# Odd layer, block behind the delta-rule scan: centred values from one product with I minus ones/64, two pairs in turn, sample tokens as one batch

**Profiler page.** One profiled execution on the slowest core, in us unless ns is written; L12 is line 12 of the kernel. 1 busy time (PEld: TensorE's weight loads), 2 busy tenths in 40 slices (PEclk: granted clock), 3 DMA queues, 4 the chain that ended last, 5 costly groups with the idle time before them and its releaser, 6 DMA issues. The chain is left out here.

```text
span 3695.7 us, 60384 instructions
## 1 busy us (share of the span) xinstructions
PE 3485.9 (94%) x25902; PEld 3273.8 (89%) x25902; DVE 1539.7 (42%) x2513; ACT 1129.0 (31%) x2105; POOL 610.3 (17%) x717
## 2 busy tenths in 40 slices
PE   8899979999999999998899995987999999999998
PEld 8898769989999999995698884866998999999997
DVE  6335464344332332335226666555334332232233
ACT  6223263223220221225435521544223321121123
POOL 1100112002110110121312375422100110010012
PEclk9999989999999999998899997998999999999999
DMA  6422311202111111115646676953200111111111
GB/s 227 109 60 64 108 28 48 79 18 47 46 46 46 46 46 46 46 35 155 227 142 216 212 202 149 248 137 88 86 29 24 46 46 50 45 49 47 46 41 65
DMA packets 457384, 323.08 MB, mean 87 GB/s; under 512 B 105134, under 2 KB 435214, under 8 KB 453870
## 3 DMA queue, kind: packets, MB, share of 16 engines
q1 hardware_dynamic: 402874, 280.72, 26.3%
q10 hardware_dynamic: 43876, 18.99, 2.0%
q0 software_dynamic: 10368, 19.51, 1.6%
HBM read 232.29 MB, written 86.96 MB: 86 GB/s over the span
## 5 line engine op out<-in xcount | busy, mean ns | idle before, releaser
L83 PE MATMUL ps<-am_y,am_wh 128*128 128x352 f32 x4944 | 1182.1, 322 | 12.4 <-PEq L2576 12.4
L83 PE MATMUL ps<-am_h,am_wh 128*128 128x352 f32 x3648 | 884.2, 324 | 1.2 <-DVE am_h L1415 1.2
L83 PEld LDWEIGHTS ps<-am_y,am_wh 128*128 128x128 f32 x4944 | 855.6, 188 | 14.7 <-issue 13.4
L83 PE MATMUL ps<-am_y,am_wl 128*128 128x352 f32 x2472 | 792.2, 320 | 0.0
L83 PEld LDWEIGHTS ps<-am_h,am_wh 128*128 128x128 f32 x3648 | 636.6, 188 | 4.2 <-DVE am_h L1415 1.4
L83 PE MATMUL ps<-am_h,am_wl 128*128 128x352 f32 x1824 | 588.6, 323 | 0.0
L83 PEld LDWEIGHTS ps<-am_y,am_wl 128*128 128x128 f32 x2472 | 463.9, 188 | 0.0
L83 PEld LDWEIGHTS ps<-am_h,am_wl 128*128 128x128 f32 x1824 | 342.7, 188 | 0.0
L1503 POOL TENSOR_TENSOR am_silu<-am_silu,rs 128x352 f32<-128x352 f32 x132 | 126.5, 960 | 1229.6 <-ACT am_silu L1359 1229.6
L1085 DVE TENSOR_TENSOR x<-ps,x 128x352 f32<-128x352 f32 x240 | 125.9, 525 | 461.8 <-PE ps L83 456.6
L83 PE MATMUL ps<-rw_parts,rw_wh 128*128 128x352 f32 (+1 forms) x1152 | 289.1, 333 | 18.9 <-PEq L2558 13.0
(11 more groups left out here) (328 smaller groups left out, 4628.3 us busy)
## 6 DMA issues: line engine op xcount, KB each, us to landing
am_w<-in_ffn_w SPq DMA_DIRECT2D x120, 512.0 KB, 3.8
rw_ra_d<-tb_rk SPq DMA_DIRECT2D x8, 1056.0 KB, 8.2
rw_kbt_d<-tb_gk SPq DMA_DIRECT2D x8, 1056.0 KB, 4.0
rw_gg_d<-tb_gk SPq DMA_DIRECT2D x8, 1056.0 KB, 6.5
fr_w<-in_xa_wk SPq DMA_DIRECT2D x8, 1024.0 KB, 5.5
fr_w<-in_xa_wv SPq DMA_DIRECT2D x8, 1024.0 KB, 5.3
am_w<-in_xa_wq SPq DMA_DIRECT2D x16, 512.0 KB, 3.8
am_w<-in_xa_wo SPq DMA_DIRECT2D x16, 512.0 KB, 3.8
```

Source lines behind the costliest of these rows:

```text
L83: mm = nc.tensor.matmul(out, l, part, start=start and n == 0, stop=stop and n == 2)
```

**Old kernel.**

- median of 3 runs: 3695.01 us (3693.85 to 3695.46)
- the profiled execution: 3697.57 us, span in the trace 3695.7 us
- mean granted TensorE clock: 0.971 of full speed
- TensorE busy, whole span: 3485.9 us (94%)
- VectorE, ScalarE, GpSimd busy: 1539.7, 1129.0, 610.3 us
- first and last work of the block: 2468.8 us and 2540.1 us

**Reference program.**

```python
RW_HD, RW_HEADS, RW_LN_EPS = 64, 16, 64e-5
...
    S, y = wkv7_scan(S0, r, decay, k, v, -kk, kk * a)
    mean = jnp.mean(y, axis=-1, keepdims=True)
    var = jnp.mean(jnp.square(y - mean), axis=-1, keepdims=True)
    y = ((y - mean) * lax.rsqrt(var + RW_LN_EPS)).reshape(B, T, D) * ln_w + ln_b
    y = y + (jnp.sum(r * k * r_k.astype(f32), axis=-1, keepdims=True) * v).reshape(B, T, D)
    out = (y.astype(h.dtype) * g) @ wo
```

**Patch.** The mean is no longer summed and taken off in two steps: a matrix `centre`, I minus ones/64 within each head, is made once, and one product with it puts the centred prompt values of a pair into two PSUM banks of 512 tokens; two pairs take turns on four banks. ScalarE squares from PSUM, and VectorE's scaling reads PSUM and writes y. The product for pair p+2 waits until pair p has been scaled. The 32 sample tokens of all 8 pairs are handled as one batch of 256 columns in two further banks, with their bonus and gate brought in by eight DMAs of their own, and five VectorE instructions behind the first pair (`sample`). The wait for bonus and gate stands before the shift instead of before the scaling.

```diff
--- before.py
+++ after.py
@@ -2422,19 +2422,26 @@
                 substitute(pool, nc.gpsimd, 1, share, per, n // (C - 1), n % (C - 1))
 
 
-def delta_post(nc, ps, a, y, bonus_d, g_d, pairones, cols, weights, parts):
+def delta_post(nc, ps, a, y, bonus_d, g_d, pairones, ident, cols, weights, parts):
 
 
     with ExitStack() as ctx:
         sb = lambda s, *shape: ctx.enter_context(nc.sbuf_tensor(f"do_{s}", [P, *shape], F32))
         sem = lambda s: ctx.enter_context(semaphore(nc, f"do_{s}"))
-        inp, sq, rs, eps = sb("in", 2, 2, TOK), sb("sq", 2, TOK), sb("rs", 2, TOK), sb("eps", 1)
-        tile_in = [sem("in0"), sem("in1")]
-        eps_set, means, centred, squares, sums, logs, scales, scaled, shifted, gated, highs, lows = (
-            sem(s) for s in ("eps_set", "means", "centred", "squares", "sums", "logs", "scales", "scaled", "shifted",
+        inp, sq, rs, eps = sb("in", 2, 2, SEQ), sb("sq", 2, SEQ), sb("rs", 2, SEQ), sb("eps", 1)
+        new_in, new_sq, new_rs = sb("new_in", 2, PAIRS, DEC), sb("new_sq", PAIRS * DEC), sb("new_rs", PAIRS * DEC)
+        centre = sb("centre", P)
+        tile_in, new_landed = [sem("in0"), sem("in1")], sem("new_landed")
+        eps_set, centre_set, centred, squares, sums, logs, scales, scaled, shifted, gated, highs, lows = (
+            sem(s) for s in ("eps_set", "centre_set", "centred", "squares", "sums", "logs", "scales", "scaled", "shifted",
                              "gated", "highs", "lows"))
+        new_centred, new_squares, new_sums, new_logs, new_scales, new_done = (
+            sem(f"new_{s}") for s in ("centred", "squares", "sums", "logs", "scales", "done"))
         block = ctx.enter_context(nc.Block())
-        n = PAIRS
+        n, HALF = PAIRS, SEQ // 2
+        new = y[:, :, SEQ:TOK]
+        by_pair = lambda t: t.rearrange("p (k t) -> p k t", k=PAIRS)
+        two_banks = lambda at: ps[:, at:at + 2, :].rearrange("p b t -> p (b t)")
 
         @block.sync
         def _(sp):
@@ -2444,10 +2451,16 @@
                 for j, src in enumerate((bonus_d, g_d)):
                     for s in range(2):
                         head = p // 2 * 4 + 2 * s + p % 2
-                        sp.dma_start(inp[s * HD:(s + 1) * HD, p % 2, j], src[head * HD:(head + 1) * HD, :])\
+                        sp.dma_start(inp[s * HD:(s + 1) * HD, p % 2, j], src[head * HD:(head + 1) * HD, 0:SEQ])\
                             .then_inc(tile_in[p % 2], 16)
                 if p < 2:
                     weights.load(sp, p)
+                if p == 1:
+                    for j, src in enumerate((bonus_d, g_d)):
+                        heads = src[:, SEQ:TOK].rearrange("(q s e d) t -> s e d q t", s=2, e=2, d=HD)
+                        for s in range(2):
+                            for e in range(2):
+                                sp.dma_start(new_in[s * HD:(s + 1) * HD, j, e::2], heads[s, e]).then_inc(new_landed, 16)
 
         @block.gpsimd
         def _(pool):
@@ -2455,24 +2468,30 @@
             for p in range(n):
                 pool.wait_ge(tile_in[p % 2], 64 * (p // 2 + 1))
                 pool.wait_ge(shifted, p + 1)
-                nc.gpsimd.tensor_tensor(y[:, p, :], y[:, p, :], inp[:, p % 2, 1], ALU.mult).then_inc(gated, 1)
+                nc.gpsimd.tensor_tensor(y[:, p, 0:SEQ], y[:, p, 0:SEQ], inp[:, p % 2, 1], ALU.mult).then_inc(gated, 1)
 
         @block.tensor
         def _(pe):
+            pe.wait_ge(centre_set, 1)
+            nc.tensor.matmul(ps[:, 6, 0:PAIRS * DEC], centre[:], new, start=True, stop=True).then_inc(new_centred, 1)
             for p in range(n + 1):
                 if p < n:
-                    if p >= 1:
-                        pe.wait_ge(centred, p)
-                    for b in range(BLOCKS):
-                        mm = nc.tensor.matmul(ps[:, b, 0:BLK], pairones[:], y[:, p, b * BLK:(b + 1) * BLK],
+                    if p >= 2:
+                        pe.wait_ge(scaled, p - 1)
+                    for i in range(2):
+                        mm = nc.tensor.matmul(ps[:, 2 * (p % 2) + i, :], centre[:], y[:, p, i * HALF:(i + 1) * HALF],
                                               start=True, stop=True)
-                    mm.then_inc(means, 1)
-                if p >= 1:
+                    mm.then_inc(centred, 1)
+                if p == 0:
+                    pe.wait_ge(new_squares, 1)
+                    nc.tensor.matmul(ps[:, 7, 0:PAIRS * DEC], pairones[:], new_sq[:], start=True, stop=True)\
+                        .then_inc(new_sums, 1)
+                else:
                     pe.wait_ge(squares, p)
                     if p >= 2:
                         pe.wait_ge(logs, p - 1)
-                    for b in range(BLOCKS):
-                        mm = nc.tensor.matmul(ps[:, 3 + b, 0:BLK], pairones[:], sq[:, (p - 1) % 2, b * BLK:(b + 1) * BLK],
+                    for i in range(2):
+                        mm = nc.tensor.matmul(ps[:, 4 + i, :], pairones[:], sq[:, (p - 1) % 2, i * HALF:(i + 1) * HALF],
                                               start=True, stop=True)
                     mm.then_inc(sums, 1)
 
@@ -2485,21 +2504,28 @@
                 act.wait_ge(centred, p + 1)
                 if p >= 2:
                     act.wait_ge(sums, p - 1)
-                nc.scalar.activation(sq[:, p % 2], y[:, p, :], ACT.Square).then_inc(squares, 1)
+                nc.scalar.activation(sq[:, p % 2], two_banks(2 * (p % 2)), ACT.Square).then_inc(squares, 1)
 
             def high(p):
+                if p == 0:
+                    act.wait_ge(new_done, 5)
                 act.wait_ge(gated, p + 1)
                 nc.scalar.activation(parts[0][:, p], y[:, p], ACT.Copy).then_inc(highs, 1)
 
+            act.wait_ge(new_centred, 1)
+            nc.scalar.activation(new_sq[:], ps[:, 6, 0:PAIRS * DEC], ACT.Square).then_inc(new_squares, 1)
             square(0)
+            act.wait_ge(new_sums, 1)
+            nc.scalar.activation(new_rs[:], ps[:, 7, 0:PAIRS * DEC], ACT.Ln, bias=eps[:], scale=1.0 / HD).then_inc(new_logs, 1)
+            act.wait_ge(new_logs, 1)
+            nc.scalar.activation(new_rs[:], new_rs[:], ACT.Exp, scale=-0.5).then_inc(new_scales, 1)
             for p in range(n):
                 if p + 1 < n:
                     square(p + 1)
                 act.wait_ge(sums, p + 1)
                 if p >= 2:
                     act.wait_ge(scaled, p - 1)
-                nc.scalar.activation(by_block(rs[:, p % 2]), blocks_of(ps, 3), ACT.Ln, bias=eps[:], scale=1.0 / HD)\
-                    .then_inc(logs, 1)
+                nc.scalar.activation(rs[:, p % 2], two_banks(4), ACT.Ln, bias=eps[:], scale=1.0 / HD).then_inc(logs, 1)
                 act.wait_ge(logs, p + 1)
                 nc.scalar.activation(rs[:, p % 2], rs[:, p % 2], ACT.Exp, scale=-0.5).then_inc(scales, 1)
                 if p < 2:
@@ -2511,31 +2537,41 @@
 
         @block.vector
         def _(dve):
-            def centre(p):
-                dve.wait_ge(means, p + 1)
-                nc.vector.scalar_tensor_tensor(out=by_block(y[:, p, :]), in0=blocks_of(ps, 0), scalar=-1.0 / HD,
-                                               in1=by_block(y[:, p, :]), op0=ALU.mult, op1=ALU.add)\
-                    .then_inc(centred, 1)
-
             def low(p):
                 dve.wait_ge(highs, p + 1)
                 nc.vector.tensor_tensor(parts[1][:, p], y[:, p], whole(parts[0][:, p]), ALU.subtract).then_inc(lows, 1)
 
-            centre(0)
+            def sample():
+
+                gain, shift = (cols[:, j].rearrange("p (k o) -> p k o", o=1).broadcast_to([P, PAIRS, DEC]) for j in range(2))
+                dve.wait_ge(new_scales, 1)
+                nc.vector.tensor_tensor(new, by_pair(ps[:, 6, 0:PAIRS * DEC]), by_pair(new_rs[:]), ALU.mult).then_inc(new_done, 1)
+                dve.wait_ge(new_done, 1)
+                nc.vector.tensor_tensor(new, new, gain, ALU.mult).then_inc(new_done, 1)
+                dve.wait_ge(new_done, 2)
+                nc.vector.tensor_tensor(new, new, shift, ALU.add).then_inc(new_done, 1)
+                dve.wait_ge(new_done, 3)
+                dve.wait_ge(new_landed, 128)
+                nc.vector.tensor_tensor(new, new, new_in[:, 0], ALU.add).then_inc(new_done, 1)
+                dve.wait_ge(new_done, 4)
+                nc.vector.tensor_tensor(new, new, new_in[:, 1], ALU.mult).then_inc(new_done, 1)
+
+            nc.vector.scalar_tensor_tensor(out=centre[:], in0=pairones[:], scalar=-1.0 / HD, in1=ident[:], op0=ALU.mult,
+                                           op1=ALU.add).then_inc(centre_set, 1)
             for p in range(n):
-                if p + 1 < n:
-                    centre(p + 1)
+                dve.wait_ge(scales, p + 1)
+                nc.vector.scalar_tensor_tensor(out=y[:, p, 0:SEQ], in0=two_banks(2 * (p % 2)), scalar=cols[:, 0, p:p + 1],
+                                               in1=rs[:, p % 2], op0=ALU.mult, op1=ALU.mult).then_inc(scaled, 1)
```

(19 more changed lines are left out.)

**Outcome.** Change in run time: +0.26%.

The changed kernel took 3709.17 us in the median of 5 runs (3700.81 to 3711.74), the kernel before 3695.46 us (3693.85 to 3704.91). The ratio is 1.0026, 95% interval 1.0015 to 1.0036, which is about 10 us of 3695. The profiled execution took 3709.17 us with a span of 3707.4 us, 11.7 us more than before; the mean granted clock is 0.968 (0.971 before).

What follows compares the result with a forecast made beforehand. The prediction took the block to be bound by one ring of waits, not an engine. Five periods +1 us, front -1, restart at the lower clock +1 to +2: about +2 on 3695, 3697 us, 8 in 10 between 3689 and 3708.

Steps and rivals of the forecast that it cites:

- the ring: Per pair, scaling, next pair's product, sums, Ln and Exp follow in turn: about 7.3 us at full clock, against 7.14 before.
- The clock: TensorE's clock: a restart at the lower clock after over 4 us idle at the block's start, +1 to +2 us.
- the five steady periods: Five middle periods from scaling to scaling, about 7.3 us each at full clock, together +1 us.
- the strongest way to slower: TensorE's clock falls in every 3.6 us gap: up to 3.4 us more, five times, 3714 us; slower by over 0.2%: 0.25.
- The front: Block start: sums need no VectorE step, -1 us; sample loads move pair 1's scaling from 2488.9 to about 2490.
- The loads for the sample tokens: Eight loads issued behind the second weight tile, ending near 2484.6, landing near 2488, while sample steps hold VectorE in order.
- The end: Close of the block: last pair without a product ahead, as before, and an unchanged tail.
- The last period: Last pair's period: no product stands ahead of its sums, as before the change.
- The tail: The work behind the block's last scaling, claimed unchanged.

**Why the prediction was right about the ring and too low in its sum.**

**Main cause of the outcome.** The changed kernel is slower by 0.26% because its new order leaves TensorE idle for 3.6 us in every pair, and the granted clock falls to 1.2 GHz in that gap; product and sums then take 6.1 to 6.6 us together, where they take 3.7 at full clock. With unwanted products added in the gap, and nothing else changed, the clock stayed at 2.4 GHz, a pair took 7.31 us in place of 10.0, the five middle pairs 36.6 us in place of 50.1, and the kernel came back to the time before (ratio 1.0002, 0.9993 to 1.0011).

**The ring: right.** The prediction said that the change takes VectorE's centring away but closes another ring: the product of the next pair waits for a scaling, the sums queue up behind the product, and Ln, Exp and the next scaling follow; 7.3 us a pair at full clock, no shorter than the 7.14 of before. Wherever the clock was full with this order of work, a pair took 7.31 us. So VectorE's work per pair fell from 6.3 us to 3.7 or less and the kernel could not gain by it. Another order opens the ring: with the sums put ahead of the next product alone, the one pair in five whose ring ran at full clock took 6.5 us, and the kernel 3697.65 us (ratio 0.9998, 0.9988 to 1.0008), although the clock still fell at times; how much of that gain is the shorter ring and how much the clock, the run does not part.

**The clock: the step that failed.** The prediction's sum had the clock stay full in the five steady periods; the only price it held for the clock was 1 to 2 us at the front. It noted that the gap in these periods, 3.6 us, lay between one of 2.9 us behind which the clock stayed and one of 4.0 us behind which it fell, and it named a fall every time as the strongest way to slower: 3.4 us a pair, five times, 3714 us. That is what happened, a little milder: 2.7 us a pair (50.1 - 36.6 = 13.5, by five), since the clock rose again before the sums were done. The doubt was put into the range and the chances (0.25 for slower by over 0.2%) instead of into the sum. The predicted 3697 us was 12 us under the median. The range, up to 3708, ended just short of 3709.17; it holds the time that the ratio gives, 1.0026 times 3695.46, about 3705 us, but by its width, for the sum lacked the main cause. The Trainium skill, TensorE: Matmul & The Clock Gate, section "HAM oscillation — how this bites in real kernels", describes a loop of this kind: a burst of products shorter than the wait for the next data, which is a DMA's there, so that every tile starts at the lower clock. This trace agrees in that every product behind such a gap starts at the lower clock, with a mean of 0.67 to 0.68 from one product to the next; but the wait here is for VectorE's scaling, and at full clock product and sums, 3.7 us, are no shorter than the gap of 3.6.

**The front: near, in part by luck.** The first scaling was expected about 1 us sooner and came 1.4 us sooner (10.5 us after the block's start, 11.9 before); in the three later runs, whose instructions up to there are the same, it came 0.2 to 1.1 us sooner. The loads for the sample tokens were expected to end issuing 15.8 us after the start, to land after 19.2 and to put the second scaling at about 21.2; measured were 15.9, 19.3 and 21.2 us. VectorE waited 3 us for these loads, but Ln and Exp of that pair, slowed by the clock, ended only 0.85 us ahead of the scaling, so the stall cost under 1 us. It is not that cheap at full clock: in the run with the gap filled, Exp ended 3.5 us ahead of the second scaling, and the stretch between the first two scalings took 10.8 us all the same, where it took 8.3 before the change.

**The end: two terms missed that nearly cancel.** The last period, said to be as before, is 1.5 us shorter (3.7 us against 5.2). In both kernels the sums of the last pair start behind Ln of the pair ahead of it, but before the change they ran at the lower clock and took 3.86 us, and now, behind a shorter gap, they run at full clock and take 1.95 (start and duration in us; first the kernel before, then the changed one):

```profile
2524.72 3.86 PE L2475 MATMUL ps<-do_sq,pairones 128*128 128x352 f32 x6 [5.12 <-ACT do_rs L2501]
```

```profile
2535.53 1.95 PE L2494 MATMUL ps<-do_sq,pairones 128*128 128x512 f32 x4 [1.30 <-ACT do_rs L2528]
```

The tail, said to be unchanged, is 1.0 us longer. The diff moves the low part of an earlier pair from ahead of the scaling to behind the shift, so four such splits stand behind the last shift instead of three. VectorE's last lines of the changed kernel:

```profile
2541.51 2.06 DVE L2567 SCALAR_TENSOR_TENSOR rw_y<-rw_y,rw_ln,do_in 128x1024 f32<-128x1024 f32 x1
2543.49 6.90 DVE L2542 TENSOR_TENSOR am_y<-rw_y,am_y 128x1056 fp32r<-128x1056 f32 x4
```

and of the kernel before:

```profile
2532.99 1.32 DVE L2535 SCALAR_TENSOR_TENSOR rw_y<-rw_y,rw_ln,do_in 128x1056 f32<-128x1056 f32 x1
2534.23 5.92 DVE L2522 TENSOR_TENSOR am_y<-rw_y,am_y 128x1056 fp32r<-128x1056 f32 x3
```

**What to carry to other kernels.**

When work is taken off one engine, write down the ring of waits that is left, in the order of each engine's program, before counting the gain: here VectorE had some 2.6 us less to do in each pair, 1.25 of it the step that was taken off, and the pair at full clock became no shorter, because the sums stood behind the next product. If the new ring leaves TensorE idle for some us in every turn, work the sum out at both clocks and do not let the length of the gap alone choose between them. Look first at whether the order can be turned so that TensorE's work is spread over the turn. A run with unwanted products in the gap shows what the clock costs.

**What the runs showed of the hardware.**

The length of a gap alone did not tell whether the clock would fall. Gaps of 2.9 us left it at full in three pairs running in the kernel before. In the changed kernel it fell in each of six gaps of 3.6 to 4.4 us, 1.0 to 2.0 us before TensorE began again. With the sums moved ahead it fell twice around gaps of 2.2 us, and with two added products twice around gaps of 1.9 us, in some pairs and not in others of the same run, and there (read in stretches of 0.1 us) up to 1.3 us after TensorE had begun again. With gaps of 0.2 us (1.1 once) it never fell within the five pairs. What decides between these is left open by these runs.

One of the gaps of 3.6 us, from 2503.8 to 2507.4 us, before and after the fall (stretch, its length, busy time of PE, PEld, DVE, ACT and POOL, granted TensorE clock, DMA share, GB/s):

```profile
2505.00:2506.10 1.10, 0.00 (x0) 0.00 (x0) 0.07 (x1) 1.10 (x2) 0.00 (x0) 1.00 0.97 250
2506.20:2507.30 1.10, 0.00 (x0) 0.00 (x0) 1.10 (x1) 0.77 (x1) 0.00 (x0) 0.50 0.49 112
```

The sample batch's multiplication with the gain, a VectorE instruction of 128x256, took 2.41 us in the changed kernel (2478.59 to 2481.00), where its neighbours of the same shape took 0.42 to 0.43; GpSimd's gate product ran from 2478.37 to 2480.72, and VectorE was done 0.3 us after it. The Trainium skill, SBUF — State Buffer, section "SBUF: two separate sides", says that a VectorE instruction with two inputs in SBUF and a GpSimd one that reads SBUF shut each other out, the later one waiting for the whole of the earlier; the trace agrees here: the next VectorE instruction, which adds the shift and also has two inputs in SBUF, began after GpSimd was done and took 0.42 us.

```profile
2478.37 2.35 POOL L2471 TENSOR_TENSOR rw_y<-rw_y,do_in 128x1024 f32<-128x1024 f32 x1 [13.13 <-DVE rw_y L2567]
```

```profile
2478.59 2.41 DVE L2550 TENSOR_TENSOR rw_y<-rw_y,rw_ln 128x256 f32<-128x256 f32 x1
2481.03 0.42 DVE L2552 TENSOR_TENSOR rw_y<-rw_y,rw_ln 128x256 f32<-128x256 f32 x1
```

The same shows in the split into the low part. In the kernel before it began at 2500.95, inside a gate product that ran from 2500.01 to 2502.43, and took 2.60 us. In the changed kernel it began at 2508.55, 0.2 us ahead of the gate product, and took 1.25 us, and the gate product took 3.23 us in place of 2.42. So half of what VectorE seems to have gained by the change is this order of starting.
